# Dense attention in a hybrid decoder layer: diagonal key blocks normed in the keys and packed into full groups, the mask added by matmuls, the division with two transfers

**Trace summary.** One profiled execution on the slowest core, in us unless ns is written; L12 is line 12 of the kernel. 1 busy time (PEld: TensorE's weight loads), 2 busy tenths in 40 slices (PEclk: granted clock), 3 DMA queues, 4 the chain that ended last, 5 costly groups with the idle time before them and its releaser, 6 DMA issues.

```text
span 1365.8 us, 26297 instructions; the slowest of 8 cores (1358.1 to 1365.8 us)
## 1 busy us (share of the span) xinstructions
PE 1220.6 (89%) x8888; PEld 634.5 (46%) x8888; DVE 501.2 (37%) x916; ACT 736.8 (54%) x1341; POOL 227.9 (17%) x282
## 2 busy tenths in 40 slices
PE   2869899999977789897888888989999999999998
PEld 2435545554544444444555554444444444444443
DVE  5646666665533424421111011554203312412311
ACT  2746667676689867567999997333202201301310
POOL 4212433422501013432300000231000000000000
PEclk9989999999999999999999999999999999999999
DMA  9994427364599415438796140699120011012001
GB/s 201 181 192 102 102 89 128 94 160 57 88 182 230 102 25 123 111 101 154 130 168 134 52 138 2 220 255 176 28 93 31 1 62 62 1 49 75 1 31 62
DMA packets 104578, 143.27 MB, mean 105 GB/s; under 512 B 34237, under 2 KB 78269, under 8 KB 103680
## 3 DMA queue, kind: packets, MB, share of 16 engines
q1 hardware_dynamic: 76848, 106.99, 31.8%
q0 software_dynamic: 27600, 34.60, 16.2%
HBM read 126.00 MB, written 41.63 MB: 123 GB/s over the span
## 4 chain that ended last, share of the span: by engine, by line
PE 65%; ACT 14%; DMA 7%; issue 6%; DVE 4%; SPq 2%; POOL 2%; ACTq 0%; DVEq 0%; POOLq 0%
PE pp L1090 16%; PE pp L1100 16%; ACT arena L1229 10%; PE pp L1000 6%; PE pp L836 4%; PE pp L850 3%; PE pp L858 3%; DMA kb_d<-arena 2%; PE pp L1070 2%; PE pp L1041 2%; PE pp L1013 2%; PE pp L923 2%; SPq L1742 1%; DMA h_d<-arena 1%; DMA arena<-xr 1%
## 5 line engine op out<-in xcount | busy, mean ns | idle before, releaser
L1229 ACT ACTIVATE arena<-pp,arena 128x1024 bf16<-128x1024 f32 (+7 forms) x384 | 293.6, 927 | 17.6 <-PE pp L1000 8.8
L1255 ACT ACTIVATE arena<-pp 128x512 f32<-128x512 f32 x128 | 76.4, 597 | 314.7 <-PE pp L1090 313.0
L1000 PE MATMUL pp<-arena 128*128 128x512 bf16 (+3 forms) x640 | 178.7, 349 | 49.3 <-ACT arena L1229 36.4
L1090 PE MATMUL pp<-arena 128*128 128x512 bf16 x1024 | 222.8, 380 | 0.0
L1100 PE MATMUL pp<-arena 128*128 128x512 bf16 x1024 | 221.7, 379 | 0.0
L1090 PEld LDWEIGHTS pp<-arena 128*128 128x128 bf16 x1024 | 100.5, 98 | 121.4 <-issue 1.4
L1100 PEld LDWEIGHTS pp<-arena 128*128 128x128 bf16 x1024 | 100.2, 98 | 120.8
L1041 PEld LDWEIGHTS pp<-arena 128*128 128x128 bf16 x2176 | 113.0, 98 | 72.8 <-issue 22.0
L1041 PE MATMUL pp<-arena 128*128 128x65 bf16 x2176 | 131.6, 195 | 16.1 <-DVE arena L1462 6.8
L1542 DVE TENSOR_TENSOR arena<-arena 128x512 bf16<-128x512 f32 x128 | 88.6, 693 | 135.9 <-ACT arena L1255 135.9
L1462 DVE TENSOR_TENSOR arena<-arena 128x128 bf16<-128x128 bf16 x128 | 32.9, 261 | 195.4 <-ACT arena L1229 195.4
(11 more groups left out here) (157 smaller groups left out, 1483.2 us busy)
## 6 DMA issues: line engine op xcount, KB each, us to landing
arena<-xr SPq DMA_DIRECT2D x48, 512.0 KB, 8.3
arena<-w_ff POOLq DMA_DIRECT2D x16, 1024.0 KB, 27.6
h_d<-arena SPq DMA_DIRECT2D x16, 512.0 KB, 9.1
arena<-h_d SPq DMA_DIRECT2D x16, 512.0 KB, 3.5
out<-arena SPq DMA_DIRECT2D x16, 512.0 KB, 2.6
va_d<-arena SPq DMA_DIRECT2D x8, 520.0 KB, 7.8
vb_d<-arena SPq DMA_DIRECT2D x8, 520.0 KB, 12.9
arena<-va_d POOLq DMA_DIRECT2D x8, 520.0 KB, 7.7
```

Of the source, the lines that this page charges most:

```text
L1000: mm = e.matmul(pairs[p][:, lo * 128:hi * 128], lhsT=P["K"][:, n * 128:(n + 1) * 128], rhs=P["Q"][:, lo * 128:hi * 128], start=True, stop= ...
L1090: mm = e.matmul(ps[b], lhsT=W13[:, kk, f * 128:(f + 1) * 128], rhs=hnT4[:, c, kk, :], start=(kk == 0), stop=(kk == 7))
L1229: e.activation(out=pf[:, i0 * 128:1024], in_=pairs[p][:, i0 * 128:1024], func=AF.Exp, scale=rkB3[:, n, h:h + 1]).then_inc(e_done, 1)
L1255: e.activation(out=rl[n % 2], in_=ps[b], func=AF.Relu).then_inc(free[b], 1)
```

**Old kernel.**

| | us |
|---|---|
| kernel before, median of 3 runs | 1365.03 (1363.77 to 1365.51) |
| the profiled execution, its own time | 1367.39 |
| span of its slowest core (1358.1 to 1365.8 over the cores) | 1365.8 |
| TensorE busy in the span | 1220.6 (89%) |
| ScalarE busy | 736.8 (54%) |
| VectorE busy | 501.2 (37%) |
| GpSimd busy | 227.9 (17%) |

**Task.**

```python
# q, k: (B, S, 8 heads, 96), already RMS-normed per head; dense group B
def causal_block_attention(q, k, v):
    scale = 1.0 / math.sqrt(dqk)
    def block_fn(args):                       # one block of 128 queries
        i, qi = args
        tq = i * Q_BLOCK + jnp.arange(Q_BLOCK, dtype=jnp.int32)
        logits = jnp.einsum('bqhd,bkhd->bhqk', qi, k).astype(jnp.float32) * scale
        logits = jnp.where((kpos[None, :] <= tq[:, None])[None, None], logits, -jnp.inf)
        p = jax.nn.softmax(logits, axis=-1)
        out = jnp.einsum('bhqk,bkhd->bhqd', p, v.astype(jnp.float32))
...
def dilated_attention(q, k, v, rel_bias):     # sliding-window group A
...
        out = jnp.sum(w * jnp.stack(os_), axis=0) / jnp.sum(w, axis=0)
...
        kb = rms_norm(kb, knorm_b_g)          # the inverse key norm
...
        mixed = jnp.concatenate([out_a, out_b], axis=-1)
        h = h + jnp.einsum('bse,ed->bsd', mixed, w_o)
        hn = rms_norm(h, norm_ffn_g)
        hid = jnp.square(jax.nn.relu(jnp.einsum('bsd,df->bsf', hn, w_ff1)))
        h = h + jnp.einsum('bsf,fd->bsd', hid, w_ff2)
```

**Patch.** The diagonal groups of a head are packed: rows of (8), (7+1), (6+2), (5+3) and (4+4) query blocks, so that 16 partly filled groups become 9 of 1,024 columns. A packed group holds several key blocks, so the inverse key norm can no longer be the exponential's per-partition scale. The projection stage therefore turns the norms with a matmul and writes them to HBM (`rk_d`); each dense load brings 2,048 of them to 96 partitions (f32), and VectorE multiplies them into the loaded diagonal keys in two products (`ks`). The causal mask is a matmul of the identity with a 0/-16384 triangle, accumulated into the scores. In the division the denominators go straight to HBM, come back broadcast to 64 partitions, and are inverted there. Loads move: the second sliding-window pair and the tables of pairs 2 and 3 are placed later, and the tables' loads go from the SyncE queue to GpSimd's.

```diff
+                O.after(2.2, lambda: rkt(s))
         O.after(1.5, stats)
+
+    def rkt(s):
+        b, u = O.bank(PP)
+        end = O.pe(span["rkt"], "rkt", s, b, u)
+        O.put("DVE", end + 0.2, "rkt", s, b, u)
+        O.put("SP", end + 0.8, "rkt", s, b, u)
+        O.free_at[b] = end + 0.6
...
-lo_last = [block(8 * M + 3, 1) for M in range(2)]
-
 
 def units_b(M):
 
+    out = [(((block(i, other), 0, 0, False),), False) for i in range(8 * M) for other in (0, 1)]
+    for rows in ((0,), (1, 7), (2, 6), (3, 5)):
+        for other in (0, 1):
+            at, pieces = 0, []
+            for i0 in rows:
+                pieces.append((block(8 * M + i0, other), i0, at, not other))
+                at += 8 - i0
+            out.append((tuple(pieces), rows == (3, 5) and other == 1))
+    out.append((tuple((block(8 * M + 4, other), 4, 4 * other, not other) for other in (0, 1)), False))
+    return out
+
+
+def spans(pieces):
+
     out = []
-    for i in range(8 * M + 8):
-        for other in (0, 1):
-            out.append((block(i, other), max(0, i - 8 * M), not other and i >= 8 * M))
+    for n, i0, at, masked in pieces:
+        end = at + 8 - i0
+        for lo, hi in ((at, min(end, 4)), (max(at, 4), end)):
+            if lo < hi:
+                out.append((lo, hi, n, i0 - at, masked and lo == at))
     return out
 
 
...
-            O.later(7, lambda: O.add("rc", d))
-            O.later(10, lambda: O.add("rb", d))
-            O.later(14, lambda: O.add("fm", d, M, h))
+            O.later(4, lambda: O.add("rb", d))
+            O.later(8, lambda: O.add("rc", d))
+            O.later(10, lambda: O.add("fm", d, M, h))
...
+bring(("b", 0, 0), ("ks", 0, 0), ("ks", 0, 1), ("lr", 2))
+for _h in range(4, 8):
+    bring(("b", _h - 3, 0), ("lb", _h))
+for _h in range(3, 8):
+    bring(("b", _h - 2, 0), ("lr", _h))
+for _h in range(1, 8):
+    bring(("b", _h - 1, 0), ("ks", _h, 0), ("ks", _h, 1))
...
-for _k, _tile in enumerate([("b", 5, 0), ("b", 5, 0), ("b", 6, 0), ("b", 6, 0), ("b", 7, 0), ("f", 0, 0), ("f", 0, 2)]):
-    bring(_tile, ("lp", 1, _k))
-for _p in (2, 3):
+for _p in (1, 2, 3):
     for _k, _tile in enumerate([("f", 0), ("f", 0), ("f", 1), ("f", 2), ("f", 3), ("n", 0), ("n", 1)]):
         bring((_tile[0], _p - 1, _tile[1]), ("lp", _p, _k))
-for _h in range(4, 8):
-    bring(("b", _h - 3, 0), ("lb", _h))
-bring(("n", 3, 0), ("lb", 8))
-bring(("n", 3, 1), ("lb", 9))
+bring(("n", 0, 0), ("lb", 8), ("lr", 8))
+bring(("n", 1, 0), ("lb", 9), ("lr", 9))
+bring(("n", 1, 0), ("ks", 8, 0), ("ks", 8, 1))
+bring(("n", 2, 0), ("ks", 9, 0), ("ks", 9, 1))
...
+                elif k == "rkt":
+                    _, s, b, u = t
+                    q.wait_ge(rk_done, s + 1)
+                    q.wait_ge(idf_done, 1)
+                    q.wait_ge(free[b], u)
+                    e.matmul(ps[b][0:32, 0:128], lhsT=rkB3[:, 4 * SEQ[s]:4 * SEQ[s] + 4, :].rearrange("p a b -> p (a b)"), rhs=identf,
+                             start=True, stop=True).then_inc(full[b], 1)
...
-                        n, i0, _ = unit
                         P = head_buf(load)
-                        for lo, hi in halves(i0):
+                        parts = spans(unit[0])
+                        for lo, hi, n, shift, masked in parts:
+                            if n >= 16 * M:
+                                q.wait_ge(ks_done, 2 * load + n % 16 // 8 + 1)
+                            first_of = lo == min(v[0] for v in parts if v[0] // 4 == lo // 4)
+                            last_of = lo == max(v[0] for v in parts if v[0] // 4 == lo // 4)
                             mm = e.matmul(pairs[p][:, lo * 128:hi * 128], lhsT=P["K"][:, n * 128:(n + 1) * 128],
-                                          rhs=P["Q"][:, lo * 128:hi * 128], start=True, stop=True)
+                                          rhs=P["Q"][:, (lo + shift) * 128:(hi + shift) * 128], start=first_of,
+                                          stop=last_of and not masked)
+                            if masked:
+                                mm = e.matmul(pairs[p][:, lo * 128:(lo + 1) * 128], lhsT=ident, rhs=tri, start=False, stop=last_of)
...
-                        n, i0, _ = unit
-                        if unit[2]:
-                            q.wait_ge(mb_done, mask_of[g] + 1)
                         pf = pb3[g % 6].rearrange("p a b -> p (a b)")
-                        for i in range(i0, 8):
-                            if first and i % 4 == 0:
-                                if ready and ready[0] == "q":
-                                    q.wait_ge(oq_done, ready[1] - 1 + i // 4)
-                                else:
-                                    pair_ready(q, ready)
-                            mm = e.matmul(ot[:, i * 128:i * 128 + 65], lhsT=pf[:, i * 128:(i + 1) * 128],
-                                          rhs=head_buf(load)["V"][:, n, :], start=first and i % 4 == 0,
-                                          stop=last or (i < 4 and n == lo_last[M]))
+                        for n, i0, at, _ in unit[0]:
+                            for i in range(i0, 8):
+                                if first and i % 4 == 0:
+                                    if ready and ready[0] == "q":
+                                        q.wait_ge(oq_done, ready[1] - 1 + i // 4)
+                                    else:
+                                        pair_ready(q, ready)
+                                c = (at + i - i0) * 128
+                                mm = e.matmul(ot[:, i * 128:i * 128 + 65], lhsT=pf[:, c:c + 128],
+                                              rhs=head_buf(load)["V"][:, n, :], start=first and i % 4 == 0,
+                                              stop=last and (n, i) == (unit[0][-1][0], 7) or unit[1] and i == 3 and i0 == 3)
...
-                        e.activation(out=pf[:, i0 * 128:1024], in_=pairs[p][:, i0 * 128:1024],
-                                     func=AF.Exp, scale=rkB3[:, n, h:h + 1]).then_inc(e_done, 1)
+                        e.activation(out=pf, in_=pairs[p], func=AF.Exp,
+                                     scale=1.0 if n >= 16 * M else rkB3[:, n, h:h + 1]).then_inc(e_done, 1)
...
-                elif k == "mb":
-                    _, g, m, unit = t
-                    i0 = unit[1]
-                    pv = pb3[g % 6].rearrange("p a b -> p (a b)")[:, i0 * 128:(i0 + 1) * 128]
-                    q.wait_ge(e_done, g + 1)
-                    e.tensor_tensor(out=pv, in0=pv, in1=tri, op=ALU.mult).then_inc(mb_done, 1)
+                elif k == "ks":
+
+                    _, load, half = t
+                    if load < 8:
+                        q.wait_ge(lb_in[load % 4], 80 * (load // 4 + 1))
+                    else:
+                        q.wait_ge(lc_in[load % 2], 80 * ((load - 8) // 2 + 1))
+                    c0 = 2048 * (load // 8) + 1024 * half
+                    keys = r3(head_buf(load)["K"][0:96, c0:c0 + 1024], 512)
+                    e.tensor_tensor(out=keys, in0=keys, in1=rk_buf(load)[:, 2 * half:2 * half + 2, :], op=ALU.mult).then_inc(ks_done, 1)
...
-                    q.wait_ge(den_in[d % 2], 16 * (d // 2 + 1))
-                    q.wait_ge(rd_out, 16 * (d - 1))
-                    e.reciprocal(out=rcp[d % 2], in_=den[d % 2]).then_inc(rc_done, 1)
+                    q.wait_ge(rb_bc[d % 2], 16 * (d // 2 + 1))
+                    e.reciprocal(out=rbc[d % 2], in_=rbc[d % 2]).then_inc(rc_done, 1)
...
+        def load_rk(q, e, load):
+            M, h = load // 8, load % 8
+            d = lc_in[load % 2] if M else lb_in[load % 4]
+            src = bass.AP(rk_d.tensor, h * S + 2048 * M, [[0, 96], [512, 4], [1, 512]])
+            e.dma_start(out=rk_buf(load), in_=src).then_inc(d, 16)
...
-                    e.dma_start(out=den[d % 2], in_=osb[d % NOSB][64:65, :]).then_inc(den_in[d % 2], 16)
-                elif k == "rc":
-                    d = t[1]
-                    q.wait_ge(rc_done, d + 1)
-                    e.dma_start(out=rd_d[d].rearrange("(p c) -> p c", c=8), in_=rcp[d % 2]).then_inc(rd_out, 16)
+                    e.dma_start(out=rd_d[d:d + 1, :], in_=osb[d % NOSB][64:65, :]).then_inc(rd_out, 16)
...
-    tri = (TAU[None, :] >= TAU[:, None]).astype(np.float32)
+    tri = np.where(TAU[None, :] >= TAU[:, None], 0.0, UNSEEN).astype(np.float32)
```

More of the change, by code:

```diff
@@ L371, in order_proj @@
             if s == 7 and k == 4:
-                for i in range(16):
-                    O.put("SP", O.clock + 3.0 + 1.4 * i, "pre", i)
+                for i in range(19):
+                    O.put("SP", O.clock + 3.0 + 1.2 * i, "pre", i)
                 O.put("POOL", O.clock + 6.0, "pre")
@@ L447, in score @@
                 if what[0][0] == "l":
-                    O.later(6, lambda what=what: O.add(*what))
+                    O.later(6 if M == 0 or what[0] != "lr" else 20, lambda what=what: O.add(*what))
+                elif what[0] == "ks" and what[1]:
```

(79 more changed lines are left out.)

66 lines of the change are left out of this document (39 added, 27 removed).

**Estimate beforehand.** The prediction took ScalarE's exponentials to bind both dense stages. Its terms, -20 (second dense), -15 (first dense), +3 (projection), +2 (key scaling) and zero for the sliding-window stage, gave -30 us: 1335 us, range 1318 to 1352.

**Outcome.** Slower: a run takes 1.3% more time than it did.

The changed kernel takes 1382.5 us (median of its runs) against 1364.4 us: a ratio of 1.0133, 95% interval 1.0116 to 1.0150. It is slower by about 18 us. A median counts all runs of a kernel, while the ratio and its interval leave out those in which the cores of one die were granted a lower clock, such as one of the changed kernel's four at 1532.0 us. The profiled execution took 1379.13 us, with a span of 1377.6 us on its slowest core (1366.7 to 1377.6 us over the cores).

What follows compares the result with a forecast made beforehand.

Steps and rivals of the forecast that it cites:

- zero net: Sliding-window stage: one division transfer less, worth a few microseconds, offset by a 1,024-column reciprocal and the second pair's loads.
- The first dense stage: First dense stage: packing the diagonal groups shortens ScalarE's exponentials; counted as 15 us less.
- 7 of 22: First dense stage: packing's 22 us cut to 15 for a 0.79 transfer share and 0.79 MB of norms per head.
- The second dense stage: Second dense stage: packing shortens ScalarE's exponentials by 22 us, counted as 20 us less.
- 95 us for 16 diagonal groups: Second dense stage: seven narrow shapes about 79 us plus 16 wide ones 16; 72 wide ones cost 73.
- The projection: Projection stage: 8 added norm transposes and copies, with TensorE full, cost about 3 us.
- the start of the dense stage: Ahead of the first scores: key scaling adds about 2 us.
- The adverse case: Norm loads stall dense heads 2 us each (+32), wide reciprocals hold the sliding-window stage 12 us: about 1379 us; slower: chance 0.05.

**Why the prediction was wrong.**

The prediction expected 1335 us, 30 less than before. The change made the kernel slower, 1382.5 against 1364.4 us, ratio 1.0133 (1.0116 to 1.0150).

**The main cause is the reciprocal.** The new division inverts the denominators after they are broadcast, over 64 partitions x 1,024 columns. One such reciprocal takes 6.53 us of VectorE (6,531 to 6,545 ns in 16), 104.6 us in sum; the old one, over 128 x 8, took 0.19 us. With a copy of the same tile in its place, and nothing else changed, the kernel took 1351.2 us, 31 less, and the sliding-window stage went from 177.0 to 147.6 us. The new division alone, put into the kernel before, cost 37 us (1401.7 against 1364.6) and lengthened the stage from 144.1 to 172.2 us. A copy takes 0.72 us: the inversion costs 9 times a copy.

**The step that failed** is the one that called the sliding-window stage "zero net": a few microseconds won by the transfer of the division that goes, lost by the wide reciprocal and the second pair's loads. The stage grew by 32.9 us in the median core (144.1 to 177.0). The reciprocal was never sized. Its small forms give little hint, since 128 x 4 takes 0.18 us and 128 x 8 takes 0.19 us. At 1,024 columns it is 6.4 ns a column (6,535 ns / 1,024). VectorE went from 52 to 140 us busy in the stage, and the additions that empty PSUM stand behind the reciprocals in its order: TensorE waited 19.7 us for them in four waits, and ScalarE 33.3 us for the matmuls behind them, where it had waited 11.4 us before and waits 12.9 us with the copy. TensorE's granted clock fell with it, to 0.89 in the stage from 0.95, and its matmuls there were busy for 141.8 us in place of 134.1. That VectorE had idle time before (two thirds of the stage) was no cover, as some of the 6.5 us blocks come at a moment when the banks have to be freed.

The Trainium skill, VectorE: DVE Perf Modes, "First, the fixed hardware budget", says that the reciprocal is an iterative divide in hardware with a repeat count of 8. In this case's trace the reciprocal took 6.53 us against 0.72 us for a copy of the same tile; that the repeats make this difference is not shown by a run.

**The moved loads** were in the same "zero", as the second pair's tiles alone. With the old division those tiles cost the sliding-window stage nothing: it took 160.2 us with them loaded in the first dense stage again, and 159.4 without. Others do cost. With the old division put back, the kernel took 1364.6 us, the same as before, and the stage 159.4 us, still 15.3 above before. With all loads at their old places as well it took 142.9 us; the norm loads and key scaling of two dense heads were left out there. With the old division, bringing back the tiles of the next dense stage takes off 7.7 us (norm loads included) and the bias tables' old places 4.8. The division's small transfers share SyncE's queue with the dense tiles that were moved ahead of them: one transfer of 4 KB took 13.3 us behind a head's tiles. GpSimd waits for these transfers, and on the slowest core of that kernel the next pair's scores waited 10.2 us for GpSimd (5.1 us before the change). In the changed kernel itself little of this is left to see: with the copy in place of the reciprocal, and the loads where the change put them, the stage is 3.5 us longer than before (147.6 against 144.1). So of its 32.9 us, 29.4 go with the duration of the reciprocal.

**The first dense stage** was to give 15 us and gave 5.5 (92.0 to 86.5). ScalarE's work fell from 83.0 to 65.9 us on the slowest cores. But the stage became transfer-bound, at a share of 0.93. With six of its norm loads cut to almost nothing it took 75.4 us, so the broadcast norms hold back 11.1 us, where the prediction allowed 7 of 22. That term was sized too low, and the 22 too high: even with the norms cut the stage is 16.6 us shorter than before, about what ScalarE's work lost. A stage that gets shorter needs its bytes in less time, and here 17.1 MB moved in 90.2 us where 15.3 MB had in 91.5: 4.7 MB of norms came in, and the second pair's tiles left.

**The second dense stage** was to give 20 us and gave 20.8 (223.1 to 202.3). The mechanism was right: the stage is ScalarE's before and after, and its work got less. The size came out partly by luck. The prediction summed busy times by shape, 95 us for 16 diagonal groups, but exponentials of neighbouring shapes overlap in these rows: over the stage the rows of the eight shapes add up to 224.6 us, and ScalarE was busy for 211.4. On the slowest cores its busy time fell to 195.0, so packing took 16.3 us off it and not 22 (the 72 packed ones are busy for 68.0 us, where 73 were counted); the other 4 us are idle time of ScalarE in the stage, 11.2 us before and 7.1 after. What removed that idle time wasn't tried.

**The projection** was to grow by 3 us and the start of the dense stage by 2; together they measured 3.8 (387.2 to 391.0, up to the first score).

**The adverse case** in the prediction came to 1379 us, near the time measured, but by other terms: 12 us for the reciprocals where they cost about 31, and 2 us a head of stalls in both dense stages where the second had next to none (ScalarE waited there 5.2 us in all for scores). Its time was right by chance, and its place outside the range was the error of weight.

The ledger, in medians over the cores: +3.8 - 5.5 + 32.9 - 20.8 + 0.5 = +10.9 us by stages, against +10.5 in the spans. The timed runs differ by 18 us; the profiled execution of the changed kernel, at 1379.1 us, is the fastest of its runs, and that of before, at 1367.4, lies above the runs of before.

**What to carry to other kernels.**

An operation that moves to a wider tile has to be priced at that width, on a row that shows it wide: a reciprocal at 8 columns says nothing about one at 1,024, and with the broadcast placed ahead of the inversion each of 64 partitions inverts all 1,024 values, which 128 partitions had shared at 8 each. Idle time of an in-order engine doesn't absorb a long instruction when short ones behind it free the buffers of the busy engine. A packed or shortened stage has to be checked for what binds next (here transfers at a share of 0.79 before), and a small latency-bound transfer should not share a queue with bulk loads that were moved ahead of it.

**What the runs showed of the hardware.**

- VectorE's reciprocal of f32 in SBUF: 190 ns for 128 x 8 and 6,534 ns for 64 x 1,024 (medians). A copy of 64 x 1,024 f32 took 719 ns on average.
- ScalarE's exponential over 1,024 columns took 0.94 us of busy time with a constant scale (68.0 / 72) and 1.03 us with a scale read per partition (131.6 / 128), in the same stage.
- Busy times of different shapes overlap: in the second dense stage of the kernel before, the eight shapes of the exponential add up to 224.6 us, where the engine was busy for 211.4.
- VectorE's product of keys and f32 norms (96 x 1,024) took 1.21 us on average in the sliding-window stage of the kernel with the copy, and 2.15 us in that stage of the changed kernel. It goes together with GpSimd's work: over the eight cores of the changed kernel, 30 of the 34 products that ran beside a computing GpSimd for over a fifth of their time took 1.99 us or more, and the 222 others 1.22 us (median); GpSimd's own products beside them took 1.99 to 2.08 us in place of 1.26. Why wasn't tried.
- The granted clock of TensorE was lower in a stretch where it waited: 0.54 of full speed between 410 and 420 us of the changed kernel, near its lower level of 1.2 GHz, where TensorE was busy for 1.6 of 10 us, and 1.00, the higher level of 2.4 GHz, in the ten microseconds before, where it was busy for 7.9. The mean over the first dense stage was 0.86, against 0.96 before and 0.93 with the norm loads cut.
